# Rope parts of the attention scores: key blocks in the two halves of the rows, matmuls issued by pairs of blocks

## The edit

Even key blocks are now held in rows 0 to 63 of KrT and odd ones in rows 64 to 127, so ACT writes each group of four blocks with two copies of 256 columns, not one of 512. QrT has the rope queries in both halves and no zeros; ACT fills it with one copy of 128 rows, not two of 64, and its clearing at the start is gone. In attention PE issues the scores of two blocks together, at even kb: the two 128-dimension matmuls (each with its mask where there is one), then the two rope matmuls, one with 64 rows in the upper half and one with 64 rows in the lower half of the array. Each pair waits for the Exp of the iteration before the current one (`pt`, it - 3 seen from the pair's first block).

```diff
--- before.py
+++ after.py
@@ -157,7 +157,7 @@
     sinQ = A("sinQ", [128, 16, 32], F32)
     xThalo = A("xThalo", [128, 8, 16, 2], BF16)
     QpT = A("QpT", [128, 4, 512], BF16)
-    QrT = A("QrT", [128, 2, 4, 512], BF16)
+    QrT = A("QrT", [128, 4, 512], BF16)
     sza = A("sza", [128, 4, 512], BF16)
     ycT = A("ycT", [128, 4, 512], BF16)
     poso_i = A("poso_i", [128, 16], I32)
@@ -558,10 +558,12 @@
             rstd_act(act, kA, ssqkn[:], rstdk[:, 4 * G:4 * G + 4, :], 192, ("k", G), bias=b192)
             yield
             yield
-            hp, col = (0 if G < 8 else 64), (G % 8) * 512
             act.wait_ge(*kE.at("krT", G))
-            act.copy(out=KrT[hp:hp + 64, col:col + 512].rearrange("p (a b) -> p a b", a=4),
-                     in_=bkb(7).rearrange("p (c t) -> p c t", c=8)[hp:hp + 64, 0:4, :]).then_inc(*kA.post("KrT", G))
+            for par in range(2):
+                hp = 64 * par
+                ins = act.copy(out=KrT[hp:hp + 64, G * 256:(G + 1) * 256].rearrange("p (a b) -> p a b", a=2),
+                               in_=bkb(7).rearrange("p (a c t) -> p a c t", a=4, c=2)[hp:hp + 64, 0:2, par, :])
+            ins.then_inc(*kA.post("KrT", G))
         f_sc(0)
         kv_rounds(front, back_a, back_b)
 
@@ -877,9 +879,7 @@
                 yield
             ptn = bkb(4 + par).rearrange("p (c t) -> p c t", c=8)
             act.wait_ge(*qD.at("qnT", m, s))
-            act.copy(out=QrT[0:64, 0, :, s * 128:(s + 1) * 128], in_=ptn[0:64, 4:8, :])
-            act.copy(out=QrT[64:128, 1, :, s * 128:(s + 1) * 128], in_=ptn[64:128, 4:8, :]).then_inc(
-                *qA.post("QrT", m, s))
+            act.copy(out=QrT[:, :, s * 128:(s + 1) * 128], in_=ptn[:, 4:8, :]).then_inc(*qA.post("QrT", m, s))
         staggered([tile(s) for s in range(4)], 4, 2)
         for h in (1, 3):
             act.wait_ge(*qE.at("Qp", m, h))
@@ -1098,21 +1098,22 @@
         nk = 16 * m + 16
 
         def scores(it, h, kb):
-            r = kb - 16 * m
+
             c0 = first_column(m, kb)
-            ps = bk[it % 4]
-            kp = 0 if kb < 32 else 1
-            kc = (kb % 32) * 128
             if it >= 4:
-                pe.wait_ge(*tA.at("pt", m, it - 4))
-            pe.matmul(ps[:, c0:512], lhsT=KcT[:, kb * 128:(kb + 1) * 128], rhs=QpT[:, h, c0:512], start=True,
-                      stop=False)
-            mmi = pe.matmul(ps[:, c0:512], lhsT=KrT[:, kc:kc + 128], rhs=QrT[:, kp, h, c0:512], start=False,
-                            stop=r < 0)
-            if r >= 0:
-                mmi = pe.matmul(ps[:, c0:c0 + 128], lhsT=idb[:], rhs=maskb[:, (c0 // 128 % 2) * 4 + r % 4, :],
-                                start=False, stop=True)
-            mmi.then_inc(*tE.post("s", m, it))
+                pe.wait_ge(*tA.at("pt", m, it - 3))
+            for i in range(2):
+                r = kb + i - 16 * m
+                ps = bk[(it + i) % 4]
+                pe.matmul(ps[:, c0:512], lhsT=KcT[:, (kb + i) * 128:(kb + i + 1) * 128], rhs=QpT[:, h, c0:512],
+                          start=True, stop=False)
+                if r >= 0:
+                    pe.matmul(ps[:, c0:c0 + 128], lhsT=idb[:], rhs=maskb[:, (c0 // 128 % 2) * 4 + r % 4, :],
+                              start=False, stop=False)
+            for i in range(2):
+                pe.matmul(bk[(it + i) % 4][:, c0:512], lhsT=KrT[64 * i:64 * i + 64, kb * 64:kb * 64 + 128],
+                          rhs=QrT[64 * i:64 * i + 64, h, c0:512], start=False,
+                          stop=True).then_inc(*tE.post("s", m, it + i))
 
         def finish(hh):
             pe.wait_ge(*tD.at("racc", m, hh * nk + nk - 1))
@@ -1120,20 +1121,17 @@
                 mmi = pe.matmul(bk[6][:, s_ * 4 + hh:s_ * 4 + hh + 1], lhsT=racc[hh % 2][:, s_ * 128:(s_ + 1) * 128],
                                 rhs=ones_f[:], start=True, stop=True)
             mmi.then_inc(*tE.post("rsum", m, hh))
-        its = iterations(m)
-        for it, h, kb in its:
+        for it, h, kb in iterations(m):
             if kb == 0:
                 scores(it, h, 0)
-                scores(it + 1, h, 1)
             c0 = first_column(m, kb)
-            if kb + 2 < nk:
+            if kb % 2 == 0 and kb + 2 < nk:
                 scores(it + 2, h, kb + 2)
             pe.wait_ge(*tA.at("pt", m, it))
             if kb == 0 and h >= 2:
                 pe.wait_ge(*tA.at("OTb", m, h - 2))
-            mmi = pe.matmul(bk[4 + h % 2][:, c0:512], lhsT=Vp[:, kb, :], rhs=pt[it % NPT][:, c0:512], start=kb == 0,
-                            stop=kb == nk - 1)
-            mmi.then_inc(*tE.post("o", m, it))
+            pe.matmul(bk[4 + h % 2][:, c0:512], lhsT=Vp[:, kb, :], rhs=pt[it % NPT][:, c0:512], start=kb == 0,
+                      stop=kb == nk - 1).then_inc(*tE.post("o", m, it))
             if h > 0 and kb == 5:
                 finish(h - 1)
         finish(3)
@@ -1535,7 +1533,6 @@
             pool.memset(zerob[:], 0.0)
             pool.memset(ones_bf[:], 1.0)
             pool.memset(ones_f[:], 1.0).then_inc(*sP.post("fills"))
-            pool.memset(QrT[:], 0.0)
             pool.wait_ge(*c_in.at("all"))
             pool.tensor_copy(out=idb[:], in_=idf[:]).then_inc(*sP.post("idb"))
             pool.wait_ge(*l_in.at("all"))
```

## The computation

```python
def reference(...):
    ...
    q = rms_norm(q, g_q)
    k = rms_norm(k, g_k)
    q = jnp.concatenate([q[..., :NOPE_DIM], apply_rope(q[..., NOPE_DIM:], cos, sin)], axis=-1)
    k = jnp.concatenate([k[..., :NOPE_DIM], apply_rope(k[..., NOPE_DIM:], cos, sin)], axis=-1)
    o_attn = causal_block_attention(q, k, v).reshape(B, S, ATTN_WIDTH)
    ...
    x = x + jnp.concatenate([y_attn, y_conv], axis=-1) @ w_o
    gate = jax.nn.sigmoid(rms_norm(x, g_pl) @ w_plg)
    return x + gate * (p_i @ w_pl)
```

## Baseline

| what | value |
|---|---|
| time, median of 3 runs | 1707.93 us (1706.45 to 1709.1) |
| profiled execution, its own time | 1705.72 us |
| its span, slowest core | 1703.8 us (cores 1691.6 to 1703.8) |
| busy over the span: PE, DVE, ACT | 64%, 56%, 56% |
| mean granted TensorE clock, the eight cores | 0.807 to 0.813 |
| attention of m = 0, 1, 2, 3: first to last start of an Exp, us | 480.2-532.2, 752.1-839.0, 1055.8-1195.5, 1417.5-1607.6 |
| granted clock, 10 us windows from 1470 to 1600 | 1.00 in each |
| granted clock, 1465.0 to 1467.5 (start of the second head of m = 3) | 0.50 |

### Its profile

How to read it: one execution, slowest core, us unless ns; L and a number is a source line. 1 busy time by engine, 2 the same in 40 slices (tenths; PEclk the granted TensorE clock), 3 DMA queues, 4 the chain that set the end, 5 groups by cost and what they waited for, 6 DMA issues and landing times.

```text
span 1703.8 us, 24156 instructions; the slowest of 8 cores (1691.6 to 1703.8 us)
## 1 busy us (share of the span) xinstructions
PE 1098.0 (64%) x6060; PEld 595.3 (35%) x6060; DVE 947.5 (56%) x1560; ACT 945.9 (56%) x1668; POOL 74.8 (4%) x144
## 2 busy tenths in 40 slices
PE   0254455533866754679776457999675387999776
PEld 0243344321533322334432223444332153444332
DVE  4476677536465324468632355888322647888722
ACT  0355567634365443359744425998343438999744
POOL 1021223300000000000000000000000000000000
PEclk9977667655878876689888658999776688999888
DMA  2455544110052110000001100000012000000001
GB/s 68 145 179 212 217 143 142 50 50 1 1 173 81 56 65 10 1 1 2 32 28 66 37 1 1 1 1 1 32 56 75 0 1 1 2 1 1 32 28 53
DMA packets 27156, 87.15 MB, mean 51 GB/s; under 512 B 4464, under 2 KB 7792, under 8 KB 27024
## 3 DMA queue, kind: packets, MB, share of 16 engines
q1 hardware_dynamic: 27024, 85.61, 14.8%
HBM read 77.21 MB, written 8.39 MB: 50 GB/s over the span
## 4 chain that ended last, share of the span: by engine, by line
PE 35%; DVE 26%; ACT 19%; issue 11%; DMA 7%; DVEq 1%; ACTq 1%; SPq 1%; POOLq 0%
DVE racc L1174 10%; ACT pt L1153 5%; PE bk L1201 4%; DMA xt<-x_kv 4%; PE bk L1134 4%; PE bk L1108 4%; PE bk L1233 3%; PE bk L1110 3%; PE bk L1263 3%; DMA xo<-x_own 2%; PE bk L955 2%; DVE ssqkn L642 2%; PE bk L451 2%; PE bk L959 1%; PE bk L769 1%
## 5 line engine op out<-in xcount | busy, mean ns | idle before, releaser
L1153 ACT ACTIVATE pt<-bk,zerob,rstdk 128x512 bf16<-128x512 f32 (+3 forms) x640 | 421.2, 723 | 54.0 <-DVE racc L1174 14.9
L1174 DVE TENSOR_TENSOR racc<-racc,pt 128x512 f32<-128x512 f32 (+3 forms) x624 | 380.5, 610 | 77.1 <-ACT pt L1153 15.5
L1134 PE MATMUL bk<-pt,Vp 128*128 128x512 bf16 (+3 forms) x640 | 223.3, 349 | 35.0 <-ACT pt L1153 30.3
L1108 PE MATMUL bk<-QpT,KcT 128*128 128x512 bf16 (+3 forms) x640 | 228.0, 356 | 18.4 <-POOLq L305 13.8
L1110 PE MATMUL bk<-QrT,KrT 128*128 128x512 bf16 (+3 forms) x640 | 227.8, 356 | 0.0
L1134 PEld LDWEIGHTS bk<-pt,Vp 128*128 128x128 bf16 x640 | 62.0, 97 | 197.6 <-issue 187.2
L500 ACT ACTIVATE sqj<-xt 128x1024 bf16<-128x1024 f32 x64 | 67.6, 1057 | 47.9 <-DMA xt<-x_kv 32.6
L1201 PE MATMUL bk<-w_o,idb 128*128 128x512 bf16 x256 | 92.2, 524 | 0.0
L1108 PEld LDWEIGHTS bk<-QpT,KcT 128*128 128x128 bf16 x640 | 63.6, 99 | 50.6 <-issue 27.4
L1110 PEld LDWEIGHTS bk<-QrT,KrT 128*128 128x128 bf16 x640 | 62.7, 98 | 23.7 <-issue 5.4
L332 ACT ACTIVATE gt<-bk,zerob 128x512 f32<-128x512 f32 x32 | 21.8, 682 | 87.8 <-PE bk L1263 87.8
(11 more groups left out here) (210 smaller groups left out, 1890.1 us busy)
## 6 DMA issues: line engine op xcount, KB each, us to landing
xt<-x_kv SPq DMA_DIRECT2D x64, 512.0 KB, 5.1
xo<-x_own SPq DMA_DIRECT2D x16, 512.0 KB, 4.1
xr<-x_own SPq DMA_DIRECT2D x16, 512.0 KB, 4.1
out_own<-outst SPq DMA_DIRECT2D x16, 512.0 KB, 2.9
wst<-w_in SPq DMA_DIRECT2D x8, 752.0 KB, 6.4
wst_b<-w_in SPq DMA_DIRECT2D x8, 752.0 KB, 5.5
wst<-w_o SPq DMA_DIRECT2D x8, 512.0 KB, 4.4
wst<-w_plg SPq DMA_DIRECT2D x8, 512.0 KB, 4.0
```

What stands on the lines that cost most here:

```text
L1108: pe.matmul(ps[:, c0:512], lhsT=KcT[:, kb * 128:(kb + 1) * 128], rhs=QpT[:, h, c0:512], start=True, stop=False)
L1134: mmi = pe.matmul(bk[4 + h % 2][:, c0:512], lhsT=Vp[:, kb, :], rhs=pt[it % NPT][:, c0:512], start=kb == 0, stop=kb == nk - 1)
L1153: act.activation(out=pt[it % NPT][:, c0:512], in_=bk[it % 4][:, c0:512], func=AF.Exp, scale=rstdk[:, kb, h:h + 1], bias=zerob[:]).then_inc ...
L1174: dve.tensor_tensor(out=rc[:, c0:512], in0=rc[:, c0:512], in1=pt[it % NPT][:, c0:512], op=ALU.add).then_inc(*tD.post("racc", m, it))
```

## A guess before measuring

The prediction took ACT's Exps to bound full-width attention, with PE's saving mostly idle. Later starts, low-clock savings and copies summed to about +1 us, giving 1709 us, range 1700 to 1722.

## On the chip

Change in run time: +0.52%.

The changed kernel takes 1716.73 us (median of 4 runs, 1713.4 to 1718.81) against 1707.45 us before: a ratio of 1.0052, with a 95% interval of 1.0033 to 1.0070. It is about 9 us slower. Its profiled execution took 1713.4 us, with a span of 1711.5 us on the slowest core.

The account below looks back on a forecast made before the run.

Parts of the forecast that it names:

- ACT sets the pace, not PE: Full-width attention: eleven Exps take 8.63 us, 0.785 us each, so ACT limits; PE needs only 0.66 us an iteration.
- nearly all of PE's saving turn into idle time: Full-width attention: nearly all of the about 0.22 us saved on PE per pair becomes idle PE.
- its cap by the 54.0 us that ACT idled: Attention: ACT idles only 54.0 us before all 640 Exps, which caps any gain.
- Five steps for six: Scores of a pair: rope matmuls side by side, if fully overlapping, save about 0.22 us of PE per pair.
- Starts of heads and stages: First bank complete later: +0.22 us at 12 head boundaries, about +3 us; +0.43 at four stage starts, +2.
- The low-clock stretches: Starts where the clock is low and PE limits: a sixth less work gives back about 2 to 3 us.
- the way to a clear loss: Clock dropping to 0.50 at more head starts, each costing about 0.4 us; slower by over 0.2% had chance 0.35.
- a narrow stretch at 1.00: Narrow attention stretch: clock stayed 1.00 with PE far from full, taken as speaking against a fall at full width.
- the rival: Head starts: clock drops to 0.50 more often, time near 1718 us; slower by over 0.2% had chance 0.35.
- The query copies: Query stage: one QrT copy of 0.58 us for two, 16 times, 9 us of ACT, counted as only -2.
- The second KrT copy: Writing KrT with two copies for one: costs at most +1 us.

## Looking back

### Why the prediction was nearly right on the time, and where its steps failed

The main cause. The change made attention 15.2 us longer (493.9 to 509.0 us), and the other stages, the query stage first with 3.1 us, gave part back; the kernel went from 1707.45 to 1716.73 us. Attention is longer for two separate reasons. First, the pair order: issued alone, with all matmuls left at 128 rows, it costs 6.9 us. Two of the four score banks are refilled together, behind the Exp of the second block and its value product. The half rows lengthen this same loop by two uncovered weight loads: in m = 1, where the low clock did not grow, the changed kernel takes 98.9 us of attention, the pair order alone 95.8 and the kernel before 93.4. With the pair issued one value product earlier the changed kernel got 8.2 us of attention back (500.8 us) and was level with the kernel before (ratio 1.0007, 0.9995 to 1.0020); with 128 rows the same step gained 3.0 us. Second, the half rows take work from PE in the narrow blocks at the end of a head, and the granted clock then falls to the 1.2 GHz level more often: 60.2 us of attention at it instead of 41.6, while the pair order alone leaves it at 42.6. Extra matmuls in these blocks brought it to 23.0 us, below that of the kernel before, and attention to 501.1 us, so this figure is more than the repair alone. Both remedies together gave 15.7 us and a kernel of 1700.52 us (1705.89 us for the kernel before, measured beside it).

The forecast was 1709 us in a range of 1700 to 1722, with 0.45 for no change and 0.35 for slower by over 0.2%; it came out 0.5% slower. That the time lies in the range owes something to luck: attention lost 15.2 us where the forecast's terms for it came to 2 or 3, and the other stages gave back 7.4 us where it had 1.

The step that failed is "ACT sets the pace, not PE". The 0.785 us per block that it was read from is DVE's: a row sum of 0.692 us and a wait of 0.093 us for the one before. Exps alone go at 0.677 us (18 in 12.19 us right after the start of a stage before the change). ACT runs ahead of DVE in a head, and this lead is what carries DVE over ACT's gap between heads. The end of the second head of m = 1 on core 1, ACT and DVE, before:

```profile
785.64 0.99 ACT L1153 ACTIVATE pt<-bk,zerob,rstdk 128x128 bf16<-128x128 f32 x2
787.70 1.45 ACT L1153 ACTIVATE pt<-bk,zerob,rstdk 128x512 bf16<-128x512 f32 x2 [1.07 <-DVE racc L1174]
785.65 3.07 DVE L1174 TENSOR_TENSOR racc<-racc,pt 128x256 f32<-128x256 f32 x7
788.65 0.43 DVE L1171 CAST racc<-pt 128x512 f32<-128x512 bf16 x1
```

and after:

```profile
795.13 0.81 ACT L1151 ACTIVATE pt<-bk,zerob,rstdk 128x128 bf16<-128x128 f32 x2 [0.32 <-PE bk L1133]
797.32 1.45 ACT L1151 ACTIVATE pt<-bk,zerob,rstdk 128x512 bf16<-128x512 f32 x2 [1.39 <-PE bk L1114]
795.12 2.01 DVE L1172 TENSOR_TENSOR racc<-racc,pt 128x256 f32<-128x256 f32 x5
798.27 0.43 DVE L1169 CAST racc<-pt 128x512 f32<-128x512 bf16 x1 [1.14 <-ACT pt L1151]
```

Before, the last row sum of a head in m = 1 began 1.80 us after the last Exp was done, and DVE did not idle at all. After, this lead was 0.9 us, and DVE idled 1.00 to 1.46 us at each head end of m = 1. The pair order and the uncovered loads make the early Exps of a head slower: in blocks 3 to 14 of the heads of m = 1 they step at 0.81 us instead of 0.71 (0.76 with the pair order alone), which is over DVE's 0.785. With the pair issued one value product earlier the lead in m = 1 was 1.80 us again and the idle time 0.18 to 0.56 us. In m = 2 and m = 3 the heads are longer and the lead at their ends is 1.80 us in both kernels; there DVE idles more between heads only because ACT's gap grew beyond what the lead covers. The forecast saw nearly all of PE's saving turn into idle time and put the loop at nothing: it had no term for how soon a bank is full again, which alone cost the 6.9 us of the pair order, and its cap by the 54.0 us that ACT idled was a cap on gains only.

"Five steps for six", 0.22 us less on PE per pair. The two matmuls did overlap, 3 ns apart. But two uncovered weight loads of about 0.1 us, one on going to 64 rows and one on coming back, took the saving. The Trainium skill says of such matmuls, in "TensorE: Matmul & The Clock Gate", Part 3, The mechanism and Measured speedup vs the span model, that they start within about 4 ns of each other; the trace agrees, with 3 ns. It says under The mechanism too that a weight load overlaps a running matmul only if it goes to another row group, right after a sentence that also allows the background weight buffer. The kernel before differs from the narrower of the two: the load at 1450.59 us for all 128 rows ran under the matmul that began at 1450.58 for the same rows. The measurement decides: loads were covered between 128-row matmuls, and uncovered where the row count changed.

Starts of heads and stages, +3 and +2 us. The stage starts were right: DVE's wait there grew by 2.3 us. The head starts were right as a mechanism and too small: ACT's gap went from 1.07 to 1.39 us at the full clock and from 1.49 to 2.03 at the low one, and with the lost lead and the falling clock DVE idled 8.5 us more between heads. The first bank now waits for two 128-dimension matmuls and an uncovered load: with the pair order alone the gap was 1.29 us, just the 0.22 us that was forecast, and the load makes the rest. The Trainium skill's page "TensorEngine Tiling (Array Packing)", Gotcha 1, warns that row tiles need different PSUM banks at once. No run here puts both matmuls in one bank, so this is not tested; here the pair holds two of the four score banks.

The low-clock stretches, -2 to -3 us. This had the wrong sign. Less work on PE did not shorten them, it made more of them, 18.6 us more. The clock was named as the way to a clear loss, and a narrow stretch at 1.00 was read as a sign against a fall at full width. For the full width that held: in m = 1 to 3, before and after the change, each fall within attention began in the last three blocks of a head, and the low clock reached into the first blocks of the next. For the narrow blocks the sign was weak: that stretch (1462.0 to 1462.5 us before the change) had PE busy for 0.41 of 0.50 us, and 3 us later the clock was at 0.50, which the forecast had in front of it. Of the 12 places where a head of m = 3 gives way to the next (three on each of cores 0 to 3), the clock fell at 4 before, at 11 after, at 4 with the pair order alone and at none with extra work in the narrow blocks. So it fell at more head starts, as the rival said. That the time came near the rival's 1718 us is in part luck, since the pair order, which the rival did not have, costs 6.9 of the 15.2 us.

The query copies, -2 us. Right in kind, a little small: 3.1 us in all, about 0.8 us per group m, although ACT does 0.57 us less for each of 16 tiles, 9.2 us in all. The kernels with 128 rows keep the query stages at 137.6 us. The second KrT copy shows nothing: the key and value stage took 277.8 us before and 278.0 after. The convolution's 2.5 us and the output projection's 2.3 us were not forecast. The four kernels with half rows in pairs have a shorter convolution (179.5 to 182.9 us), but the one with half rows block by block has not (about 188 us), and over all eight cores the changed kernel has 51.4 us of low clock in it, where it had 61.5; why was not tried. The output projection varies from 359 to 365 us among kernels whose code for it is the same, so its 2.3 us are not put down to the change.

### What to carry to other kernels

The engine with the steadiest step is the pace, but an engine that is faster by a little can still be on the path: ask what its lead is used for, and take the slower engine's idle time at each restart as the measure. Packing small matmuls into halves of the array must save more than its changes of row count cost (here 0.22 us against two times 0.1), and issuing in pairs makes the buffers turn over in pairs; count the loop from "consumed" to "ready again" before the saving. Where the matmul engine has spare time, removing work from it can lower its clock just before it is needed, as here at the ends of heads; look at the granted clock of those stretches before counting the saving.

### What the runs showed of the hardware

Changing between 128-row and 64-row matmuls left the weight load uncovered each time, about 0.1 us at the 2.4 GHz level (0.53 us instead of 0.43 to the rope pair, 0.32 instead of 0.22 behind it).

With such a change on both sides of every third matmul, PE ran at the 1.2 GHz level for 779 of 866 us of attention, and at a granted clock of 0.81 for 32 more. One stretch of 3 us had PE busy for 3.00 us and a granted clock of 0.50; in the kernel before, three 128-row matmuls per 0.785 us held 1.00. What exactly kept it low was not tried.

An ACT copy of bf16 from PSUM cost by its columns, not by its rows: 0.578 us for 64 rows of 512 columns, 0.586 us for 128 rows of 512, and 0.366 us (median) for 64 rows of 256.
